# One software pipeline from the output projection to the norm ahead of the FFN, with the decay preparation and the memory keys moved ahead of the attention

### What does this kernel compute?

```python
h = _rms_norm(x, g_mix_pre)
proj = h @ w_in                              # q, k, v, DeltaNet q/k/v, gate, alpha, beta
attn_o = _window_attention(...)              # +-128 tokens, 8 heads, 2 kv heads
dn_o = _gated_deltanet(...)                  # conv, per-direction decay, chunked delta rule
mix = jnp.concatenate([attn_o, dn_o], axis=-1) @ w_out
x = x + _rms_norm(mix, g_mix_post)
c = _memory_cross_attention(_rms_norm(x, g_cross_pre), _rms_norm(mem, g_mem), w_cq, w_ckv, w_co)
x = x + _rms_norm(c, g_cross_post)
f = _swiglu(_rms_norm(x, g_ffn_pre), w_gate_up, w_down)
x = x + _rms_norm(f, g_ffn_post)

def _memory_cross_attention(h, mem_n, w_q, w_kv, w_o):
    q = h @ w_q; kv = mem_n @ w_kv           # heads of 256
    p = softmax(einsum('bqhd,bkhd->bhqk', q, k) * 256 ** -0.5)
    return einsum('bhqk,bkhd->bqhd', p, v) @ w_o
```

### Which lines change?

- The phases `oproj` to `norm_d` become one phase, `mid`: 32 steps, in each of which every engine works on several tiles at different depths. In step g the output projection takes tile g, its norm and residual g-1, the transposes g-2, the query projection unit g-6, the scores g-8, softmax and values g-9, the cross output projection tile g-13, its norm g-13, the transposes for the FFN g-15. A unit is one head of 512 tokens.
- The residual is added by VectorE right behind the scaled product, into the tile into which `x` was loaded; GpSimd does nothing but issue loads there. The root and the reciprocal of the norm become Ln and Exp on ScalarE.
- Scores are taken with the tokens on the partitions, VectorE takes the row maxima, ScalarE the exponentials with their sums; the probabilities are divided, transposed on TensorE and copied before the product with the values. Scores and that product share one pair of PSUM banks.
- A new phase `mem` between `proj` and `attn` does the memory's norm, keys and values, and the decay preparation, whose bounce through DRAM then runs beside `attn`; `dnp` keeps only its memsets.
- In `dn` the tiles Dx, D2 and eg have one buffer where they had two, kqg has three where it had four, and the exponential eg is made at beat 5 of a unit in place of beat 1. `w_out` is loaded at beat 6 of the last unit, into the tile kqT.
- `w_down` and the first two blocks of `w_gate_up` are loaded during `mid`.

The diff, cut to its core (the phases removed are those described above):

```diff
+        mixT = A.alloc("mixT", [128, 8, S_LEN], BF16, top=True)
+        attn_oT, dn_oT = mixT[:, 0:4, :], mixT[:, 4:8, :]
...
+        wcq = A.view("kqT", [128, 8, D], BF16, at=16384)
+        wco = A.alloc("wco", [128, 8, D], BF16, top=True)
         x1 = A.alloc("x1", [128, NT, D], F32)
...
+            begin(pe, "mem")
+            pe_norm(pe, "c", 2, norm_c_mem)
+            pe.wait_ge(dp_v, 10)
...
+            k = 0
+            for q4 in range(2):
+                pe.wait_ge(d_wm0 if q4 == 0 else d_wm1, 16)
+                if q4 == 0:
+                    pe.wait_ge(n_eva, 9)
+                    pe.wait_ge(n_evd, 9)
+                for nn in range(4):
+                    if k == 6:
+                        pe.wait_ge(dp_v, 13)
+                    for c in range(8):
+                        ins = pe.matmul(out=bank(k % 8)[:, 0:256], lhsT=wsm[q4][:, c, nn * 128:(nn + 1) * 128], rhs=memT[:, c, :], start=c == 0, stop=c == 7)
+                    ins.then_inc(kv_mm, 1)
+                    k += 1
+            for q4 in range(2):
+                pe.wait_ge(d_wm0 if q4 == 0 else d_wm1, 32)
+                for mt in range(2):
+                    pe.wait_ge(kv_a, k - 7)
+                    for c in range(8):
+                        ins = pe.matmul(out=bank(k % 8), lhsT=memT[:, c, TS[mt]], rhs=wsm[q4][:, c, :], start=c == 0, stop=c == 7)
+                    ins.then_inc(kv_mm, 1)
+                    k += 1
+            pe.wait_ge(kv_a, 6)
+            pe.wait_ge(dp_v, 19)
+            for s_ in range(3):
+                for w_ in range(2):
+                    ins = pe.transpose(out=bankb(5)[:, 3 * w_ + s_, :], in_=gxs[:, s_, w_, :], identity=identb)
+            ins.then_inc(dp_m, 1)
+            pe.wait_ge(dp_m, 2)
+            pe.wait_ge(kv_mm, 12)
...
+        def pair_o(t):
+            return 2 if t % 2 and t < 7 else 0
+        def pair_c(t):
+            return 0 if t % 2 and t >= 5 else 1
+        def on(g, off):
+            return 0 <= g - off < 16
...
+        def pe_mid(pe):
+            def tbank(kind, i):
+                n = TNO[(kind, i)]
+                if n:
+                    pe.wait_ge(m_te, n)
+            for g in range(MB):
+                if on(g, 13):
+                    c_ = g - 13
+                    if c_ == 0:
+                        pe.wait_ge(d_wco, 32)
+                    pe.wait_ge(m_oc, 4 * (c_ // 4) + 4)
+                    if c_ >= 5:
+                        pe.wait_ge(m_s2, c_ - 1)
+                        pe.wait_ge(m_s1, 16)
+                    elif c_:
+                        pe.wait_ge(m_s2, c_)
+                    for c in range(8):
+                        for hf in range(2):
+                            ins = pe.matmul(out=bank(2 * pair_c(c_) + hf), lhsT=mixT[:, c, TS[c_]], rhs=wco[:, c, CS[hf]], start=c == 0, stop=c == 7)
+                    ins.then_inc(m_c, 1)
+                if on(g, 15):
+                    t = g - 15
+                    pe.wait_ge(m_h2, t + 1)
+                    tbank("t3", t)
+                    for c in range(8):
+                        ins = pe.transpose(out=bankb(7)[:, c, :], in_=hb2[t % 2][:, TS[c]], identity=identb)
+                    ins.then_inc(m_t3, 1)
+                if on(g, 6):
+                    u = g - 6
+                    if u == 0:
+                        pe.wait_ge(d_wcq, 16)
+                    pe.wait_ge(m_te, TNO[("t2", 4 * (u // 4) + 3)] + 1)
+                    if u:
+                        pe.wait_ge(m_qv, u)
+                    mid_q(pe, u, 0)
+                if on(g, 9):
+                    u = g - 9
+                    pe.wait_ge(m_pn, u + 1)
+                    tbank("tp", u)
+                    for mt in range(2):
+                        for i in range(4):
+                            ins = pe.transpose(out=bankb(7)[:, 4 * mt + i, :], in_=Pb[u % 2][:, i, TS[mt]], identity=identb)
+                    ins.then_inc(m_tp, 1)
+                if on(g, 6):
+                    u = g - 6
+                    pe.wait_ge(m_qa, u + 1)
+                    mid_q(pe, u, 1)
+                if on(g, 9):
+                    u = g - 9
+                    pe.wait_ge(m_te, TNO[("tp", u)] + 1)
+                    for dc in range(2):
+                        for mt in range(2):
+                            ins = pe.matmul(out=bank(4 + dc), lhsT=vc[:, mt, TS[2 * (u % 4) + dc]], rhs=PTb[u % 2][:, mt, :], start=mt == 0, stop=mt == 1)
+                    ins.then_inc(m_v, 1)
+                if on(g, 0):
+                    if g == 0:
+                        pe.wait_ge(d_wo, 48)
+                    elif 2 <= g < 7:
+                        pe.wait_ge(m_s1, g - 1)
+                    elif g >= 7:
+                        pe.wait_ge(m_s1, g)
+                    for c in range(8):
+                        for hf in range(2):
+                            ins = pe.matmul(out=bank(2 * pair_o(g) + hf), lhsT=mixT[:, c, TS[g]], rhs=wo[:, c, CS[hf]], start=c == 0, stop=c == 7)
+                    ins.then_inc(m_o, 1)
+                if on(g, 8):
+                    u = g - 8
+                    pe.wait_ge(m_qa, u + 1)
+                    pe.wait_ge(m_qv, u + 1)
+                    if u:
+                        pe.wait_ge(m_oc, u)
+                    else:
+                        pe.wait_ge(m_s1, 6)
+                    for i in range(4):
+                        for dc in range(2):
+                            ins = pe.matmul(out=pbig[2][:, 256 * i:256 * i + 256], lhsT=qcb[u % 4][:, dc, TS[i]], rhs=kcT[:, 2 * (u % 4) + dc, :], start=dc == 0, stop=dc == 1)
+                    ins.then_inc(m_s, 1)
+                if on(g, 2):
+                    t = g - 2
+                    pe.wait_ge(m_h1, t + 1)
+                    tbank("t2", t)
+                    for c in range(8):
+                        ins = pe.transpose(out=bankb(7)[:, c, :], in_=hb1[t % 2][:, TS[c]], identity=identb)
+                    ins.then_inc(m_t2, 1)
+            pe.wait_ge(m_t3, 16)
...
+        def mid_q(pe, u, dc):
+            for c in range(8):
+                ins = pe.matmul(out=bank(6), lhsT=wcq[:, c, TS[2 * (u % 4) + dc]], rhs=mixT[:, c, CS[u // 4]], start=c == 0, stop=c == 7)
+            ins.then_inc(m_q, 1)
...
-                    pe.wait_ge(e_ex, n)
+                if n >= 2:
+                    pe.wait_ge(e_ex, n - 1)
...
-            elif r == 1:
-                pe.wait_ge(e_dx, n + 1)
+            elif r == 5:
+                pe.wait_ge(e_dx, min(n + 2, NU))
+                if n >= 3:
+                    pe.wait_ge(s_o, n - 2)
                 pe.matmul(out=bank(6), lhsT=Ltab[0:96, u, :], rhs=Rtab[0:96, :], start=True, stop=True).then_inc(e_ep, 1)
...
+        def act_rms(act, src, col, s_, n):
+            act.activation(out=mjunk, in_=src, func=AF.Square, accum_out=small[:, col:col + 1]).then_inc(s_, 1)
+            act.wait_ge(s_, 3 * n + 1)
+            act.activation(out=small[:, col + 1:col + 2], in_=small[:, col:col + 1], func=AF.Ln, scale=1.0 / D, bias=EPS).then_inc(s_, 1)
+            act.wait_ge(s_, 3 * n + 2)
+            act.activation(out=small[:, col + 1:col + 2], in_=small[:, col + 1:col + 2], func=AF.Exp, scale=-0.5).then_inc(s_, 1)
+        def act_mid(act):
+            for g in range(MB):
+                if on(g, 1):
+                    t = g - 1
+                    act.wait_ge(m_o, t + 1)
+                    act_rms(act, pbig[pair_o(t)][:], 2 * (t % 4), m_a1, t)
+                if on(g, 9):
+                    u = g - 9
+                    mx, nb = small[:, 32 + 4 * (u % 2):36 + 4 * (u % 2)], small[:, 40 + 4 * (u % 2):44 + 4 * (u % 2)]
+                    act.wait_ge(m_mx, u + 1)
+                    act.mul(out=nb, in_=mx, mul=-1.0 / 16).then_inc(m_nb, 1)
+                    act.wait_ge(m_nb, u + 1)
+                    if u >= 2:
+                        act.wait_ge(m_tp, u - 1)
+                    for i in range(4):
+                        ins = act.activation(out=Pb[u % 2][:, i, :], in_=pbig[2][:, 256 * i:256 * i + 256], func=AF.Exp, scale=1.0 / 16, bias=small[:, 40 + 4 * (u % 2) + i:41 + 4 * (u % 2) + i], accum_out=small[:, 48 + 4 * (u % 2) + i:49 + 4 * (u % 2) + i])
+                    ins.then_inc(m_p, 1)
+                if on(g, 13):
+                    t = g - 13
+                    act.wait_ge(m_c, t + 1)
+                    act_rms(act, pbig[pair_c(t)][:], 16 + 2 * (t % 4), m_a2, t)
+                if on(g, 6):
+                    u = g - 6
+                    act.wait_ge(m_q, 2 * u + 1)
+                    if u >= 4:
+                        act.wait_ge(m_s, u - 3)
+                    act.copy(out=qcb[u % 4][:, 0, :], in_=bank(6)).then_inc(m_qa, 1)
+                if on(g, 1):
+                    t = g - 1
+                    act.wait_ge(m_x1, t + 1)
+                    act_rms(act, x1[:, t, :], 8 + 2 * (t % 4), m_n1, t)
+                if on(g, 9):
+                    u = g - 9
+                    act.wait_ge(m_v, u + 1)
```

(149 more changed lines are left out.)

592 lines of the change are left out of this document (172 added, 420 removed).

### What does the profiler show before the change?

How to read it: one execution, slowest core, us unless ns; L and a number is a source line. 1 busy time by engine, 2 the same in 40 slices (tenths; PEclk the granted TensorE clock), 3 DMA queues, 4 the chain that set the end, 5 groups by cost and what they waited for, 6 DMA issues and landing times.

```text
span 1764.4 us, 24347 instructions; the slowest of 8 cores (1751.9 to 1764.4 us)
## 1 busy us (share of the span) xinstructions
PE 1325.5 (75%) x8195; PEld 674.7 (38%) x8195; DVE 548.6 (31%) x904; ACT 685.5 (39%) x1280; POOL 542.3 (31%) x433
## 2 busy tenths in 40 slices
PE   1248767678657659988739349887599999799997
PEld 1123331123223338876614224333344444344443
DVE  2453110001110148888714611343512111111111
ACT  3310035546655439988713611543511111111111
POOL 0013245543221238899816100035000012100012
PEclk9999785569787869999969579999599999899999
DMA  7300230000100000000044360353144411344301
GB/s 168 126 0 7 37 48 0 1 1 8 17 1 0 1 10 3 2 2 3 2 108 143 61 116 16 48 91 65 36 72 74 82 31 53 73 82 73 60 36 60
DMA packets 37812, 80.25 MB, mean 45 GB/s; under 512 B 5018, under 2 KB 20646, under 8 KB 37566
## 3 DMA queue, kind: packets, MB, share of 16 engines
q0 software_dynamic: 26928, 46.44, 16.7%
q1 hardware_dynamic: 10766, 32.27, 5.5%
HBM read 116.54 MB, written 8.59 MB: 71 GB/s over the span
## 4 chain that ended last, share of the span: by engine, by line
PE 59%; ACT 11%; DMA 9%; issue 7%; POOL 6%; DVE 6%; SPq 0%; ACTq 0%; POOLq 0%; DVEq 0%
PE pb L654 17%; PE pb L669 15%; PE pb L462 4%; PE pb L731 4%; PE pb L587 3%; PE pb L741 3%; DMA arena<-x 2%; ACT arena L360 2%; PE pb L475 2%; ACT arena L951 2%; PE pb L851 2%; DMA arena<-w_gu 2%; DVE arena L380 1%; DMA arena<-w_out 1%; POOL arena L1499 1%
## 5 line engine op out<-in xcount | busy, mean ns | idle before, releaser
L654 PE MATMUL pb<-arena 128*128 128x512 bf16 x1408 | 309.7, 383 | 23.9 <-DMA arena<-w_gu 23.7
L669 PE MATMUL pb<-arena 128*128 128x512 bf16 x1216 | 268.1, 384 | 28.2 <-DMA arena<-w_out 21.9
L654 PEld LDWEIGHTS pb<-arena 128*128 128x128 bf16 x1408 | 138.1, 99 | 195.2 <-issue 34.4
L669 PEld LDWEIGHTS pb<-arena 128*128 128x128 bf16 x1216 | 119.8, 99 | 176.2 <-issue 36.6
L424 POOL TENSOR_TENSOR arena<-arena 128x1024 f32<-128x1024 f32 x48 | 112.6, 2347 | 227.1 <-DVE arena L420 227.1
L1312 DVE TENSOR_TENSOR arena<-pb,arena 128x512 bf16<-128x512 f32 x88 | 56.8, 686 | 277.1 <-ACT arena L1038 276.9
L1038 ACT ACTIVATE arena<-pb 128x512 bf16<-128x512 f32 x88 | 47.8, 594 | 244.9 <-PE pb L654 244.8
L395 PE MATMUL pb<-arena 128*128 128x128 bf16 x400 | 50.6, 306 | 117.7 <-DVE arena L380 117.7
L410 ACT ACTIVATE arena<-pb 128x1024 f32<-128x1024 f32 x48 | 49.2, 1024 | 227.6 <-PE pb L669 227.6
L1108 ACT CAST arena<-pb 128x512 bf16<-128x512 f32 x224 | 124.4, 602 | 15.5 <-PE pb L855 12.0
L1482 POOL DMA_DIRECT2D arena<-w_gu x44 | 23.4, 532 | 313.3 <-PE pb L654 277.6
(11 more groups left out here) (197 smaller groups left out, 2125.2 us busy)
## 6 DMA issues: line engine op xcount, KB each, us to landing
arena<-w_gu POOLq DMA_DIRECT2D x44, 512.0 KB, 5.5
arena<-x SPq DMA_DIRECT2D x32, 512.0 KB, 3.6
out<-arena SPq DMA_DIRECT2D x16, 512.0 KB, 2.6
arena<-w_inr POOLq DMA_DIRECT2D x6, 1024.0 KB, 15.0
arena<-w_dn POOLq DMA_DIRECT2D x3, 1536.0 KB, 25.4
arena<-w_ckv POOLq DMA_DIRECT2D x4, 1024.0 KB, 11.8
arena<-w_cq POOLq DMA_DIRECT2D x2, 1024.0 KB, 10.2
arena<-w_co POOLq DMA_DIRECT2D x2, 1024.0 KB, 12.1
```

Source lines behind the costliest of these rows:

```text
L654: ins = pe.matmul(out=bank(B + 2 * a_ + nn), lhsT=w_[:, c, a_, :], rhs=h3T[:, c, CS[tg * 2 + nn]], start=c == 0, stop=c == 7)
L669: ins = pe.matmul(out=p2[:, CS[hf]], lhsT=lhs(c), rhs=w_[:, c, CS[hf]], start=c == 0, stop=c == nk - 1)
```

### What were the times without the change?

| | |
|---|---|
| time, median of 3 | 1765.11 us (1761.45 to 1767.96) |
| the profiled execution's own time | 1765.93 us |
| its span (slowest core; all: 1751.9 to 1764.4) | 1764.4 us |
| busy PE / DVE / ACT / POOL | 1325.5 / 548.6 / 685.5 / 542.3 us |

### Faster or slower?

Run time went up by 0.54%.

| | before | after |
|---|---|---|
| time, median of 12 runs each | 1767.16 us | 1776.15 us |
| ratio of the undisturbed runs, 95% interval | | 1.0054 (1.0034 to 1.0073) |
| span of the slowest core, all cores | 1764.4 (1751.9 to 1764.4) | 1777.6 (1757.2 to 1777.6) |

The account below looks back on a forecast made before the run. No engine is full; fences, the loads behind them and two norms bound the phases from output projection to the FFN's norm. 39 + 381 - 37 - 6 - 335 = 42 us less gives 1723 us, range 1680 to 1765.

Parts of the forecast that it names:

- The moved work ahead of the attention: Memory phase before the attention: estimated 37 us added, the decay chain overlapping the memory's norm, keys, values and half their weights.
- The decay preparation ahead of DeltaNet: Between convolution and DeltaNet: 39 us of decay preparation leave the path.
- DeltaNet: DeltaNet phase: same work with fewer buffers, no change in time.
- The wait for w_out: Ahead of the output projection: w_out, issued some nine beats earlier, holds the start back 6 us in place of 23.
- The pipeline: The one phase from output projection to the FFN's norm: goes by its dependencies and takes 335 us in all.
- steps to 320 us: Pipeline: first steps about 60 us, four steps 60, three at 17 each, nine at 13, tail 30; sum about 320.
- a granted clock of 0.82: Pipeline: the clock granted before at TensorE 92 of 134 us busy; for it 15 us were added.
- two thirds busy: Pipeline: TensorE would be only two thirds busy.
- the 381 us of the old phases: Output projection to the FFN's norm: 381 us, TensorE busy for 262, taken off the path whole.
- The residual additions on VectorE: Pipeline, around each norm: an addition of about 1.2 us, estimated from the scaled product.
- The strongest way to the other side: Pipeline: clock falls to 1.2 GHz, 24 steps cost 3 us more each, time 1795 us; chance of slower 0.10.

### Why was the prediction wrong?

The forecast was 1723 us, 42 us less; measured were 1776.15 us, ratio 1.0054 (1.0034 to 1.0073). **The main cause: the memory's keys and values and the decay preparation, which the change moved to a place ahead of the attention, stand there unhidden and cost 56.6 us, and the pipeline that was left in the middle is no shorter than the fenced phases (phases that an engine enters only when all engines have left the one before) that it replaced: 342 us where these took 314, the memory's part not counted.** The figures are means over the eight cores, but for this 314 and the memory's part, which are core 0's. In round numbers the change costs 57 us ahead of the attention, 28 in the pipeline, 8 in DeltaNet and 3 in small parts; it saves the 44 us of the memory's part in the middle, 25 of decay preparation and 19 of waiting for w_out. That is 8 us more.

Against the forecast 50.5 us are missing: 19.6 ahead of the attention, 14.3 in the decay preparation, 7.8 in DeltaNet, and some 9 in the rest (the pipeline 7 longer, the wait for w_out 5 better, 4 because the old middle with that wait took 377 us on the mean and not core 0's 381, and 3 in small parts).

**The moved work ahead of the attention, forecast 37 us, measured 56.6: the step that failed most.** From the last projection to the attention's first matmul the kernel before took 9.4 us and the changed one 66.0. The forecast let the memory phase (the memory's norm, keys and values) cover the decay preparation and put nothing down for the tables' way through DRAM, which was to run beside the attention. It does not, because the attention's first need, the sink logits, is loaded by the same queue behind it. In the changed kernel SyncE issues the first write of the tables at 288.05 us and the logits at 304.48; TensorE, VectorE and ScalarE do nothing between. With that one load issued first, the stretch ahead of the attention fell from 66.0 to 47.7 us and the kernel ran at 0.9923 of the kernel before. With separate buffers for the values' weights as well, it fell to 38.6 us, and the ratio was 0.9893 (0.9875 to 0.9911). So 27.4 of the 56.6 us were an order of issue and a shared buffer; the other 29.2, the norm, keys, values and decay chain, are what moving the work to this place costs.

**The decay preparation ahead of DeltaNet, forecast 39 us gone, measured 24.7 (33.7 us became 9.0).** The window of 39 us that was taken held some 6 us in which DeltaNet's first unit was already at work. And 9 us stay: when the convolution ends, GpSimd clears tiles before DeltaNet may begin. The rows of the changed kernel, core 0:

```profile
666.18 6.07 POOL L1530 MEMSET arena<- 128x7168 bf16 x1 [27.15 <-ACTq L1019]
672.19 0.99 POOL L1532 MEMSET arena<- 128x512 bf16 x2
673.33 0.59 PE L864 MATMUL pb<-arena 128*128 128x512 bf16 x1 [9.04 <-POOL arena L1532]
```

Before, the same memsets ran from 605.8 to 616.4 us, inside the preparation, and DeltaNet waited for the tables until 637.1. The forecast should have asked what remains in the phase when its longest chain leaves.

**DeltaNet, forecast no change, measured 7.8 us more (253.6 became 261.4).** "The same work with fewer buffers" is no argument for the same time. In the kernel before, with the single buffers and the later exponential alone, the phase took 258.6 us in place of 253.6. The early load of w_out alone costs it 0.8 us; about 2 us are shown by neither. Which of the buffers or beats makes the 5.0 was not tried.

**The wait for w_out, forecast 6 us left of 23: right in kind, and better than forecast.** 20.1 us became 1.3 (23 was core 0's window). Put into the kernel before by itself, this move gave 0.9926 (0.9896 to 0.9957), as much as the whole change gave, this move included, once the load of the sink logits was put first (0.9923).

**The pipeline, forecast 335 us, measured 342: near in size, in part by luck, and never held against what it replaces.** The forecast added up steps to 320 us and put 15 on top, because it expected a granted clock of 0.82. The clock was 0.88 (on core 0 0.92 from the first scores to the last ones, where most of the time goes, and 0.73 only behind them), and the steps themselves were longer: on core 1 67.7 us to the first scores where 60 were forecast, from there 14.9 us from one unit's scores to the next where its terms give 14.3 on the mean, and 51.5 us behind the last scores where they give 43. So the 15 us covered steps that were sized too small more than a slow clock. It also called TensorE two thirds busy, where the 262 us that it had read are 78% of its 335; measured were 248 of 342, 73%. And the 381 us of the old phases were taken as one price. 22 us of them were the wait for w_out (core 0), and 44.2 belonged to the memory's norm, keys, values and the waits for loads around them, which the change only moves: 314 are left to compare with. The forecast took all 381 off and charged the memory phase 37 us, so its sum was consistent; but it did not see that its own estimate already made the pipeline longer than the phases.

Why 342 for 314, with TensorE busy for 248 us, VectorE for 194 and ScalarE for 153? There is more work: the old phases, without the memory's part, had VectorE busy for 132 us. And there is the order of the work. One unit of the cross attention (a head of 512 tokens) passes through one pair of PSUM banks (PSUM is the memory that TensorE writes into) for scores and for values, so the next unit's scores wait for the whole round. Here is VectorE's part of one round, with the transposes of the probabilities (L681) and the scores (L715) on TensorE, in order of time, core 1 of the changed kernel:

```profile
1127.13 0.18 DVE L1360 RECIPROCAL arena<-arena 128x4 f32<-128x4 f32 x1 [2.48 <-ACT arena L1060]
1127.41 0.87 DVE L1363 TENSOR_SCALAR arena<-arena 128x256 bf16<-128x256 bf16 x4
1128.20 0.68 DVE L1336 COPY arena<-pb 128x1024 bf16<-128x1024 bf16 x1
1128.80 1.27 DVE L1331 SCALAR_TENSOR_TENSOR arena<-pb,arena 128x1024 f32<-128x1024 f32 x1
1129.03 0.61 PE L681 MATMUL pb<-arena 128*128 128x128 bf16 x8 [1.96 <-DVE arena L1336]
1130.18 1.23 DVE L1376 TENSOR_TENSOR arena<-arena 128x1024 f32<-128x1024 f32 x1
1131.33 0.68 DVE L1382 COPY arena<-pb 128x1024 bf16<-128x1024 bf16 x1
1131.93 0.68 DVE L1388 CAST arena<-pb 128x512 bf16<-128x512 f32 x1
1134.48 1.03 PE L715 MATMUL pb<-arena 128*128 128x256 bf16 x8 [1.30 <-ACT arena L1081]
1136.14 1.28 DVE L1331 SCALAR_TENSOR_TENSOR arena<-arena 128x1024 bf16<-128x1024 f32 x1 [3.54 <-ACT arena L1043]
1137.35 0.68 DVE L1336 COPY arena<-pb 128x1024 bf16<-128x1024 bf16 x1
1137.95 1.22 DVE L1346 TENSOR_REDUCE arena<-pb 128x4 f32<-128x1024 f32 x1
```

The copy that the value matmuls need (L1382) stands behind a product and an addition of another tile (L1331, L1376): its transposes end at 1129.64, and it starts 1.7 us later. The row maxima (L1346), whose scores TensorE has written at 1135.5, start at 1137.95, 2.4 us later, behind a product that itself waited 3.54 us for a norm on ScalarE and a copy of another tile. These are not dependences of the data; they come from the place in an engine's order. The Trainium skill's page "PSUM — Partial Sum Buffer", section "Engine vs sequencer instructions", says the same of the hardware: the queues of ScalarE, VectorE and GpSimd are strict FIFO; the trace agrees, with 2.4 us in which the maxima's scores were ready and VectorE stood, copied and multiplied for other tiles; for the first 0.6 of them it did nothing. With the copy moved ahead of the product and the addition, and nothing else changed, the middle took 325.3 us in place of 341.9. So the order is a cause that is shown, and worth 16.6 us against the 28 us by which the pipeline exceeds the old phases. What makes the rest is not shown: that the shared pair of banks sets it was argued from the chain and not tried, and the softmax in its new form (row maxima, divided probabilities, their transposes and a copy, which the old one did without) puts more steps into each round, which was not tried either.

**The residual additions on VectorE, counted as about 1.2 us each: right, and close to neutral.** They take 1.23 us where GpSimd took 2.35. Given back to GpSimd they made the pipeline's first and last steps 1.2 us longer and the typical step with a cross projection and a unit 0.9 shorter, and the middle took 340.8 us in place of 341.9. VectorE's load does not bound the pipeline.

**The strongest way to the other side was the wrong one.** It had the clock fall to 1.2 GHz through the pipeline. The granted clock there was 0.88 on core 0. The old phases, without the wait for w_out, had 0.83, and the larger part of them, from the queries on, had 0.88 as well; so the clock rose a little and did not fall. The way that came was a serial stretch ahead of the attention, because the forecast counted the moved work by its size and not by what waits for its queue.

The Trainium skill's page "Perfetto Trace Analysis", section "Optimization Strategy" (under "Identifying Performance Opportunities"), says that a kernel with several regimes may gain by interleaving them. Here the interleaving by itself did not: 342 us against 314 in fenced phases, with TensorE's work about the same and 61 us more on VectorE, the 314 counted from the trace of phases that don't overlap.

### What carries over to other kernels?

When work is moved to another place, write down for the phase behind that place its first need and which queue delivers it, and issue that first: one small load behind the fifteen transfers of the tables cost 18 us, more than the 15.3 us by which the middle became shorter. When one pipeline replaces fenced phases, first take out of the old time what only moves away, and compare one round through the shared buffers times the number of rounds with the rest; 16 units at 13 to 17 us, 14.9 on the mean, were two thirds of the pipeline, though TensorE was busy for 73% of it and VectorE for 57%. In a pipeline on engines that work in order, put what the next engine of the tightest round waits for ahead of all work of other tiles, on TensorE as well as on VectorE, and try the cheap part of a big change alone: loading w_out at beat 6 of DeltaNet's last unit, and not behind the whole phase, gave 0.7% by itself.

### What did the runs show of the hardware?

- A load of eight numbers landed 3.6 to 5.7 us after its issue (the range over eight cores) when it was issued behind two loads of 1 MB, the fifteen transfers of the tables and a load of 512 KB (on core 0 the DMA share was 0.98 in the 16.5 us ahead of it), and 1.2 to 2.3 us after it when it was issued ahead of them.
- The fifteen transfers of the tables took 16.0 us from the first write to the last read's issue beside the two loads of 1 MB, and 7.6 us in the kernel before with nearly no traffic beside them (core 0 of each).
- An addition of 128x1024 float32 takes 2.35 us on GpSimd and 1.23 on VectorE, and moving 32 of them from one to the other changed a stage of 342 us by 1.
- The granted clock was 0.83 in the fenced phases without their wait for w_out, the memory's part included, and 0.88 in the pipeline that replaced them, with TensorE busy for 73% of either, and it was 0.50 to 0.58 in the 24 us ahead of the attention in which TensorE stood (core 0).
